# A conditioned decoder block on eight cores: conversions, norm totals and final waits placed elsewhere

## What was changed

Of the 33 slabs of the second FFN's weights, 28 are converted ahead instead of all; the other 5 are loaded with conversion by the first job of the second FFN, straight into its buffers, and written back to DRAM by it for the later jobs (both forms are in the kernel before; the first job of the first FFN uses them). Of the 28, 16 are spread over the second and third pair instead of 24, and 12 instead of 9 over the single job of tile 6, to 0.85 of it instead of 0.6. In the first FFN's norms other than the first pair's, the total is placed only once the simulated TensorE clock is 6 us past the end of the sum of squares. The waits for the last stores of the output are taken out of GpSimd's program in the block and are made by SyncE behind the barrier that closes the block.

```diff
--- before.py
+++ after.py
@@ -21,7 +21,7 @@
 N_CORES = 8
 NF1 = 33
 NMW = 14
-W2A = 33
+W2A = 28
 WU = 540
 CVD = (0,)
 CVP = (1, 2, 3)
@@ -755,6 +755,9 @@
         def landed(si, margin):
             return lambda: core.force or PE.clock > max([r.tw for r in r_x[si]]) + margin
 
+        def settled(r, margin):
+            return lambda: core.force or PE.clock > r.tw + margin
+
         xticks = [0]
 
         def paced(gi):
@@ -806,6 +809,8 @@
                     yield from stats(xs[si], r_x[si], st)
                     got = yield lambda: bankM.take(1)
                     bank = got[0]
+                    if gi > 0:
+                        yield settled(st[6], 6)
                     yield total(st, bank)
                     yield rstd_ops(rstd_m, r_rm, bank, 1.0 / D)
                     bankM.give(bank)
@@ -1051,11 +1056,11 @@
                     return
             if not bg and not bgdone:
                 npair = NF1 * max(1, len(pairs) - 1)
-                w_in = 24
+                w_in = 16
                 seq = sorted([((j + 0.5) / 64, "m") for j in range(64)] + [((j + 0.5) / NMW, "c") for j in range(NMW)]
                              + [((j + 0.5) / max(1, w_in), "w") for j in range(w_in)])
                 bg.extend([(f * npair * 0.93, kind) for f, kind in seq])
-                bg.extend([(npair + (j + 0.5) / (W2A - w_in) * NF1 * 0.6, "w") for j in range(W2A - w_in)])
+                bg.extend([(npair + (j + 0.5) / (W2A - w_in) * NF1 * 0.85, "w") for j in range(W2A - w_in)])
                 bgdone.append(1)
             bgn[0] += 1
             while bg and bg[0][0] <= bgn[0]:
@@ -1460,9 +1465,6 @@
             @block.gpsimd
             def _(h):
                 replay(PL, h)
-                for smh, v in final_vals:
-                    if v:
-                        h.wait_ge(smh, v)
 
             @block.tensor
             def _(h):
@@ -1475,6 +1477,9 @@
             @block.vector
             def _(h):
                 replay(DVE, h)
+        for smh, v in final_vals:
+            if v:
+                nc.sync.wait_ge(smh, v)
     return nc
```

## The program it belongs to

```python
def ada_rmsnorm(x, g, shift, scale):
    return rmsnorm(x, g) * (1.0 + scale[:, None, :]) + shift[:, None, :]

def swiglu_ffn(h, w_in, w_out):
    gate, up = jnp.split(h @ w_in, 2, axis=-1)
    return (jax.nn.silu(gate) * up) @ w_out

mod = silu(c) @ w_mod + b_mod                  # nine vectors per sequence
x = x + 0.5 * gt1 * swiglu_ffn(ada_rmsnorm(x, g_ffn1, sh1, sc1), w_ffn1_in, w_ffn1_out)
h = ada_rmsnorm(x, g_mix, sh2, sc2)
u_val, u_gate, u_x, u_y = split(h @ w_in)
y_mix = concat([conformer_conv_group(u_val, u_gate, ...), rglru_group(u_x, u_y, ...)]) @ w_out
x = x + gt2 * y_mix
x = x + 0.5 * gt3 * swiglu_ffn(ada_rmsnorm(x, g_ffn2, sh3, sc3), w_ffn2_in, w_ffn2_out)
return ada_rmsnorm(x, g_final, f_shift, f_scale)
```

## The kernel as it stood

| what | before |
|---|---|
| median of 3 executions | 2371.24 us (2370.72 to 2375.65) |
| profiled execution: its own time, its span | 2372.01 us, 2370.5 us |
| spans of cores 0 to 7 | 2345.0, 2363.2, 2362.3, 2370.2, 2349.3, 2367.9, 2370.5, 2360.1 us |
| TensorE busy, share of the span (core 6) | 2254.4 us, 95% |
| DMA, mean rate | 189 GB/s |
| TensorE waits for `sb_fs<-b`, 60 to 1230 us, core 0 | 3.6 us, 3 times |

### Its profile

One profiled execution on the slowest core, in us unless ns is written; L12 is line 12 of the kernel. 1 busy time (PEld: TensorE's weight loads), 2 busy tenths in 40 slices (PEclk: granted clock), 3 DMA queues, 4 the chain that ended last, 5 costly groups with the idle time before them and its releaser, 6 DMA issues.

```text
span 2370.5 us, 34236 instructions; the slowest of 8 cores (2345.0 to 2370.5 us)
## 1 busy us (share of the span) xinstructions
PE 2254.4 (95%) x10933; PEld 1013.2 (43%) x10933; DVE 1325.7 (56%) x2143; ACT 955.7 (40%) x1486; POOL 283.3 (12%) x544
## 2 busy tenths in 40 slices
PE   1999999999999899999999999999999999999996
PEld 0444444444444344444444444444444444444444
DVE  6333334524434475774786386486487587477523
ACT  3213213203111434644655436426446556454522
POOL 0012110020000111201200120111111111110000
PEclk9999999999999999999999999999999999999998
DMA  9899799799877675644655565556456456464453
GB/s 263 186 240 208 201 199 226 206 226 259 207 186 182 177 204 172 208 152 156 203 193 182 177 195 191 160 165 227 143 175 217 160 171 213 149 187 147 138 187 101
DMA packets 124240, 446.86 MB, mean 189 GB/s; under 512 B 18864, under 2 KB 21296, under 8 KB 123056
## 3 DMA queue, kind: packets, MB, share of 16 engines
q1 hardware_dynamic: 93040, 332.54, 43.8%
q0 software_dynamic: 31024, 112.13, 21.5%
HBM read 426.87 MB, written 71.30 MB: 210 GB/s over the span
## 4 chain that ended last, share of the span: by engine, by line
PE 85%; DMA 8%; ACT 2%; issue 2%; DVE 2%; POOL 1%; SPq 0%; ACTq 0%; DVEq 0%; POOLq 0%
PE ps L465 82%; DMA sb_fs<-b 4%; PE ps L1214 2%; DMA sb_x<-x 2%; DMA sb_fs<-w 1%; DMA sb_hidA<-wmod 1%; POOL sb_x L425 1%; DMA y<-sb_x 1%; PE ps L876 1%; ACT sb_sgf L442 0%; ACT L442 0%; DVE sb_rstdm L449 0%; ACT sb_x L442 0%; DVE sb_ntmp L445 0%; DMA sb_cs<-bm 0%
## 5 line engine op out<-in xcount | busy, mean ns | idle before, releaser
L465 PE MATMUL ps<-sb_hb,sb_fs 128*128 128x512 bf16 x5632 | 1250.3, 383 | 47.0 <-DMA sb_fs<-b 17.5
L465 PEld LDWEIGHTS ps<-sb_hb,sb_fs 128*128 128x128 bf16 x5632 | 554.6, 99 | 727.2 <-issue 80.9
L465 PE MATMUL ps<-sb_hidA,sb_fs 128*128 128x512 bf16 x2222 | 491.3, 379 | 1.0 <-DVE sb_hidA L449 1.0
L442 ACT ACTIVATE sb_sgf<-ps 128x512 f32<-128x512 f32 x352 | 205.7, 592 | 436.7 <-PE ps L465 414.9
L449 DVE TENSOR_TENSOR sb_hidA<-ps,sb_sgf 128x512 bf16<-128x512 f32 x286 | 195.4, 688 | 268.6 <-PE ps L465 197.6
L465 PEld LDWEIGHTS ps<-sb_hidA,sb_fs 128*128 128x128 bf16 x2222 | 217.1, 98 | 262.5 <-issue 1.9
L465 PE MATMUL ps<-sb_hb,sb_cs 128*128 128x512 bf16 x992 | 224.1, 379 | 0.7 <-DMA sb_cs<-bm 0.5
L1204 POOL DMA_DIRECT2D sb_urep<-sb_ub x256 | 131.3, 521 | 688.6 <-PE ps L465 317.9
L445 DVE SCALAR_TENSOR_TENSOR sb_x<-ps,sb_gth,sb_x 128x512 f32<-128x512 f32 (+1 forms) x131 | 96.6, 738 | 177.8 <-PE ps L465 171.9
L442 ACT ACTIVATE sb_ntmp<-sb_x 128x512 f32<-128x512 f32 (+1 forms) x170 | 104.4, 623 | 216.0 <-DVE sb_x L445 109.1
L445 DVE SCALAR_TENSOR_TENSOR sb_ux<-sb_ub,sb_vecs,sb_ux 128x512 f32<-128x512 bf16 x240 | 179.6, 749 | 9.8 <-DVE sb_ux L445 0.5
(11 more groups left out here) (119 smaller groups left out, 1368.8 us busy)
## 6 DMA issues: line engine op xcount, KB each, us to landing
sb_fs<-b SPq DMA_DIRECT2D x396, 512.0 KB, 4.3
sb_cs<-bm SPq DMA_DIRECT2D x78, 512.0 KB, 3.9
sb_x<-x POOLq DMA_DIRECT2D x96, 256.0 KB, 8.1
sb_cs<-wmod SPq DMA_DIRECT2D x46, 512.0 KB, 15.5
sb_rs<-bm SPq DMA_DIRECT2D x34, 512.0 KB, 4.7
sb_fs<-w POOLq DMA_DIRECT2D x33, 512.0 KB, 10.6
b<-sb_fs SPq DMA_DIRECT2D x33, 512.0 KB, 9.7
b<-w POOLq DMA_DIRECT2D x33, 512.0 KB, 10.4
```

The lines of the kernel that those rows point to most:

```text
L442: return Op(ACT, lambda h: [h.activation(out=out, in_=in_, func=func, **kw)], reads, writes, cost, tset)
L465: out.append(h.matmul(ps[:, bank, :], lhsT=l, rhs=r, start=(first and k == 0), stop=(last and k == n - 1)))
```

## Timing with the edit

Faster: a run takes 0.67% less time than it did.

| what | before | after |
|---|---|---|
| median of all executions timed side by side | 2376.45 us (6) | 2364.47 us (6) |
| ratio after to before, 95% interval | | 0.9933 [0.9907, 0.9958] |
| span of the profiled slowest core | 2370.5 us (core 6) | 2352.5 us (core 1) |
| last store's issue to the end of the span, each core | 11.0 to 11.2 us | 2.2 to 2.5 us |

The kernel is faster by 0.67%, some 16 us; the interval allows 10 to 22 us. Two of the six executions on each side were slow by 5% or more (after, with the cores of one die at a lower granted clock): they are in the medians, but not in the ratio, nor in any comparison further down.

A forecast was written before the change was run, and what follows sets the result against it. The prediction took TensorE as nearly always busy in the first FFN's pairs and the single stage, waiting last for weight slabs. Its terms, 4.5 + 3 + 1 + 1.5 - 1, gave about 9 us: 2362 us, range 2350 to 2372 us.

The forecast's parts named there:

- The term of the end: After the last store's issue: with the barrier ahead of the waits, some 1.5 us overlap the last store's landing.
- The term of the pairs: First FFN's pairs: 8 of 24 conversions leave, 12 MB less, so 4 to 5 us of weight waits before 590 us go.
- The term of the single job: Single stage behind the pairs, 12 conversions for 9: its first wait of 7.6 us goes in part, 3 us with the clock.
- The term of the totals: Norm totals placed later: at most the 3.2 us of TensorE's waits on the squares, counted as 1 us.
- The rival that forecast slower: Last 5 slabs' loads queue on GpSimd, TensorE waits 3 us each, pairs' waits stay: 2378 us; slower by over 0.2%: 0.09.

## Looking back

### Why the prediction was right in direction and range, and on which terms it failed

**What made the kernel faster.** Over half of the 16 us is the end of the program (of the 10 to 22 us that the interval allows, 40 to 90%). With the final waits moved alone, the stretch from the last store's issue to the end of the span fell from 11.1 to 2.2 us on every core, and the kernel took 2358.2 and 2361.5 us for 2371.0 us. Before, GpSimd waited for the last stores of the output and only then came to the DRAIN that closes its part of the block, which took 8.6 us on each of the eight cores and ended 0.2 us before the span. With the same waits made by SyncE inside the block, ahead of the barrier, GpSimd's DRAIN began 103 us before the end, and the stretch was 2.5 us. So the saving of 8.9 us is this DRAIN, 8.6 us, standing behind a wait that another engine could make, and 0.3 us by the barrier's place. What the DRAIN does in its 8.6 us no row shows; GpSimd's own last transfer had landed 98 us before it began on core 6.

In the Trainium skill, the page "Runtime: NRT & Kernel Launch", section "The ~15µs preamble/postamble breakdown", gives about 1.5 us to the barrier that comes behind a kernel. No row here shows that one; the barrier that closes the block, which is another, took 0.2 us on core 6.

**The term of the end was mis-sized.** The prediction gave this part 1.5 us: with the barrier ahead of the waits, so much of the end would overlap the last store's landing. It measured 8.9 us. The rows before had room for more: 11.2 us between the last store's issue and the span's end, of which the landing is 2.2 us. The prediction took the other 9 us as a fixed end and did not ask which engine stood in them.

**The term of the pairs was right where it acts.** The prediction had 4 to 5 us of weight waits go with 8 conversions fewer in the pairs. With the conversions moved alone the pairs ended 6.0 us earlier, and the waits for slabs in the third pair fell from 4.8 to 1.3 us a core. None of this was left at the end of the program.

**The term of the single job failed.** The prediction had its first wait of 7.6 us go in part, for 3 us with the clock. It put the three conversions more in this job at nothing, and the five loads with conversion in the job behind it at 1 us. The single job and the job behind it took back nearly all: by 1050 us the lead was 1.2 us, and the change of the conversions alone measured 1.001 [0.9991, 1.003]. In the output phase of tile 6, which had no weight wait before, 2.2 us a core of them appeared and the DMA share went from 0.59 to 0.73; the phase became 2.9 us longer, and 4.9 us in the whole change. How little room there is shows in the same 12 conversions placed in the first 0.6 of the job: 2386.6 us, with 20.5 us of waits a core. The load of conversions was moved into a later stage that loads the mixer's weights as well. The prediction had 6.5 us for the conversions (4.5 + 3 - 1) and 1.5 us for the end, and the runs show nothing and 8.9 us: the two errors nearly cancel, and it is luck that a forecast of 9 us, which had the gain mostly in the conversions, came as near as it did.

**The term of the totals was wrong in kind.** The prediction set a cap of 3.2 us, by the two waits of TensorE on squares between 200 and 1000 us, and counted 1 us. Both are of the mixer's norms and are still there after (0.7 and 2.5 us before, 0.7 and 4.9 us after, each on its slowest core), so the edit won nothing where it was said to act. Yet with the totals changed, alone or with others, the last matmul ended 6 to 10 us earlier in three profiles, where unchanged programs differ by up to 5 us. What is clear of noise are 4.4 us in one phase, the output phase of the second FFN of tile 1, on every core. There a group of 16 of the mixer's matmuls changed its place and filled a later phase in which TensorE had waited 3.6 us for the mixer's squares. Timed, the totals alone gave 0.9985 [0.9956, 1.0014], and the mean span of the eight cores was 2355.3 us for 2358.8 us: worth about 3.5 us, not clear of noise in the time. The total of tile 7's norm moved by 5 us to right ahead of that phase; why the scheduler then placed just this group later was not traced.

**The rival that forecast slower did not come.** It had TensorE waiting for each of the last five slabs behind GpSimd's queue. In the kernel after those loads were issued between 1048 and 1111 us, and in the whole of that job, from some 955 to 1130 us, no core waited for a slab of any kind.

**What stays open.** Waits and totals without the conversions measured 0.9952 [0.9935, 0.9970], the whole 0.9933 [0.9907, 0.9958]. Whether the conversions give some us beside the other two, though nothing alone, can't be told from these intervals. The landmarks (6.0 and 6.5 us at the last matmul) speak against it, and so does the mean span of the cores: 12.7 us less without the conversions, 10.5 us less with them. With the waits alone it fell by 10.2 us, so what the totals add on top of the waits, 2.5 us by the mean span, is not clear of noise either.

### What to carry to other kernels

Look at what stands between the last store and the end of the span, ask which engine makes the last wait, and look up the view of the line that closes the block: the wait belongs on an engine whose remaining instructions are short (here SyncE's DRAIN took 0.13 us or less, GpSimd's 8.6 us). A transfer load moved out of a stage that waits for it does not vanish: here it came back in the stage that received it. Read the receiving stage's DMA share and its waits before the gain is booked, phase by phase on the mean of all cores. A small edit in a greedy schedule is worth what the new order is worth, and not what the edited instruction waited for.

### What the runs showed of the hardware that was not expected

GpSimd's DRAIN behind its last wait held the end of the program for 8.6 us on each of eight cores, though GpSimd's own last transfer had long landed. Begun 103 us before the end of the span it was no shorter, 9.2 to 10.2 us, but nothing waited for it. In one execution, three conversions more in 0.6 of the single job, 1.5 MB each, cost 15.7 us of that phase at a DMA share of 0.85 against 0.81: the waits were two to four on a core (14.3 us the longest) and not many short ones, and the granted clock of the phase was 0.92 for 0.97, a mixture of its two levels, 1.2 and 2.4 GHz.
